# Gates of 64 more tokens placed by adding transfers instead of one-hot products

## The edit

Of block 1 the first 64 tokens (`SKIP`) now get their gates by adding transfers too. Those of its first six heads are issued in `mix_out`, between those of block 0; those of its last two heads are issued at the start of `peer`. The one-hot stage has 80 groups instead of 96 and 10 half batches instead of 12. The zeroed part of `sel` grows from two to three batches. The place of a number in `sel` is worked out in three operations of VectorE where there were five, and now for both blocks.

```diff
+SKIP = SELB
+LATE_STEPS = 2
...
-        zero = sb("zero", [P, 2 * P])
+        zero = sb("zero", [P, 2 * (P + SKIP)])
...
-                act.dma_start(sel[:, pairs, 0:P // SELB].rearrange("a i q two t -> a i (q two t)"),
-                              zero[:].unsqueeze(1).to_broadcast([P, KEYS // 4, 2 * P])).then_inc(sel_zeroed, 16)
+                act.dma_start(sel[:, pairs, 0:(P + SKIP) // SELB].rearrange("a i q two t -> a i (q two t)"),
+                              zero[:].unsqueeze(1).to_broadcast([P, KEYS // 4, 2 * (P + SKIP)])).then_inc(sel_zeroed, 16)
...
+    def scatter(self, nc, pool, sel, block, h, index):
+
+        rows = P if block == 0 else SKIP
+        done = self.scattered if block == 0 else self.half_scattered
+        need(pool, done, 16 * TOPK * h)
+        for k in range(TOPK):
+            at = block * P + h * TOPK + k
+            pool.indirect_dma_start(sel.rearrange("a i q two (t o) -> (a i q two t) o", o=1),
+                                    bass.IndirectOffsetOnAxis(ap=index[0:rows, k:k + 1], axis=0),
+                                    self.picks[D_GATE][0:rows, at:at + 1], None,
+                                    compute_op=ALU.add).then_inc(done, 16)
...
             for h in range(PH):
-                pool.wait_ge(R.routed, 2 * h + 1)
-                pool.wait_ge(R.gated, 2 * h + 1)
-                need(pool, R.scattered, 16 * TOPK * h)
-                for k in range(TOPK):
-                    pool.indirect_dma_start(...)
+                for block in range(2):
+                    if block == 0 or h < PH - LATE_STEPS:
+                        pool.wait_ge(R.routed, 2 * h + block + 1)
+                        pool.wait_ge(R.gated, 2 * h + block + 1)
+                        R.scatter(nc, pool, sel, block, h, sel_index[:, block, h, :])
             pool.wait_ge(R.scattered, 16 * TOPK * PH)
...
-                if unit_block(n) < DB - MB:
-                    own.now(route_experts(nc, dve, own, R, n, chosen[:]))
-                    own.step(nc.vector.tensor_scalar(half_u[:], chosen[:], 0.5, -0.25, ALU.mult, ALU.add))
-                    nc.vector.tensor_scalar(chosen[:], chosen[:], float(SELB), base[:], ALU.mult, ALU.add)
-                    own.hold()
-                    own.now(nc.vector.tensor_copy(half_f[:], half_u[:]))
-                    own.now(nc.vector.scalar_tensor_tensor(out=chosen[:], in0=half_f[:], scalar=float(PAIR - 2 * SELB),
-                                                           in1=chosen[:], op0=ALU.mult, op1=ALU.add))
-                    nc.vector.tensor_copy(sel_index[:, unit_head(n), :], chosen[:]).then_inc(R.routed, 1)
+                b, h = unit_block(n), unit_head(n)
+                if b < 2:
+                    rows = P if b == 0 else SKIP
+                    picked = chosen[:] if b == 0 else R.picks[D_CHOSEN][:, pick_place(n)]
+                    own.now(route_experts(nc, dve, own, R, n, picked))
+                    own.now(nc.vector.tensor_scalar(half_u[0:rows], picked[0:rows], 0.5, -0.25, ALU.mult, ALU.add))
+                    own.now(nc.vector.tensor_scalar(low[0:rows], picked[0:rows], float(SELB), base[0:rows, b:b + 1],
+                                                    ALU.mult, ALU.add))
+                    to = R.late_index[:, h - PH + LATE_STEPS, :] if b == 1 and h >= PH - LATE_STEPS else sel_index[:, b, h, :]
+                    nc.vector.scalar_tensor_tensor(out=to[0:rows], in0=half_u[0:rows], scalar=float(PAIR - 2 * SELB),
+                                                   in1=low[0:rows], op0=ALU.mult, op1=ALU.add).then_inc(R.routed, 1)
...
-        M_GROUPS = MB * P // 4
+        M_GROUPS = (MB * P - SKIP) // 4
         PER_BATCH = SELB // 4
-        HALVES = 2 * MB * P // SELB
-        LATE_PICKS = {40: 2}
+        HALVES = 2 * (MB * P - SKIP) // SELB
+        LATE_PICKS = {26: 2}
...
                 if x == HALVES - 2:
                     sp.wait_ge(pick_turned, MB)
+                    sp.wait_ge(R.half_scattered, 16 * TOPK * PH)
...
+            for h in range(PH - LATE_STEPS, PH):
+                R.scatter(nc, pool, sel, 1, h, R.late_index[:, h - PH + LATE_STEPS, :])
             for r in range(RING):
                 u_row(r)
```

More of the change, by code:

```diff
@@ L1143, in __init__ @@
             sem("best_ready"), sem("gates_ready"), sem("routed"), sem("gated"))
-        self.scattered = sem("scattered")
+        self.scattered, self.half_scattered = sem("scattered"), sem("half_scattered")
+        self.late_index = sb("late_index", [P, LATE_STEPS, TOPK], U32)
+    def scatter(self, nc, pool, sel, block, h, index):
[8 more added lines that the diff above has]
+                                    compute_op=ALU.add).then_inc(done, 16)
 D_CHOSEN, D_GATE, D_FIRST, D_SECOND = range(4)
@@ L1269, in mix_out @@
         base_u = sb("base_u", [P, 1], U32)
-        base = sb("base", [P, 1])
+        base = sb("base", [P, 2])
         chosen = sb("chosen", [P, TOPK])
+        low = sb("low", [P, TOPK])
         half_u = sb("half_u", [P, TOPK], U32)
-        half_f = sb("half_f", [P, TOPK])
-        sel_index = sb("sel_index", [P, PH, TOPK], U32)
+        sel_index = sb("sel_index", [P, 2, PH, TOPK], U32)
         ps_y = psum("ps_y", [P, 4, P])
@@ L1613, in _ @@
             own.now(nc.vector.tensor_copy(R.count[:], count_u[:]))
-            own.now(nc.vector.tensor_copy(base[:], base_u[:]))
-            own.now(nc.vector.tensor_scalar(base[SELB:P, :], base[SELB:P, :], float(SELB), None,
+            own.now(nc.vector.tensor_copy(base[:, 0:1], base_u[:]))
+            own.now(nc.vector.tensor_scalar(base[:, 1:2], base[:, 0:1], float(2 * P), None, ALU.add))
+            own.now(nc.vector.tensor_scalar(base[SELB:P, 0:1], base[SELB:P, 0:1], float(SELB), None,
                                             ALU.add))
@@ L1785, in _ @@
                 sp.wait_ge(staged, 2 * (PER_BATCH * (batch + 1) - 1) + hh + 1)
-                to = sel[:, hh * 32:(hh + 1) * 32, (DB - MB) * P // SELB + batch].rearrange("a i two t -> a i (two t)")
+                to = sel[:, hh * 32:(hh + 1) * 32, ((DB - MB) * P + SKIP) // SELB + batch].rearrange("a i two t -> a i (two t)")
                 parts = stage_parts(x % 4)
@@ L1945, in pick_copy @@
                 act.wait_ge(pick_turned, b + 1)
-                need(act, sel_made, (b - 1) * (P // 4))
+                need(act, sel_made, (b - 1) * (P // 4) - SKIP // 4)
                 nc.scalar.activation(pickedT[:, b % 2, 0:3], ps_t[:, 0:3, :], ACT.Copy)
@@ L1950, in hot_last @@
             def hot_last(j):
-                b, t = j // (P // 4), j % (P // 4) * 4 + 3
+                b, t = (4 * j + SKIP) // P, (4 * j + SKIP) % P + 3
                 act.wait_ge(pick_out, b + 1)
@@ L1999, in load_sel @@
                         act.wait_ge(sel_out[i], sel_stores(i))
+                    act.wait_ge(R.half_scattered, 16 * TOPK * PH)
                 need(act, h_made, 2 * (r - 1))
@@ L2085, in hot @@
             def hot(j):
-                b = j // (P // 4)
+                b, t = (4 * j + SKIP) // P, (4 * j + SKIP) % P
                 dve.wait_ge(pick_out, b + 1)
                 need(dve, sel_made, j - 1)
-                t = j % (P // 4) * 4
                 nc.vector.tensor_tensor(hot_a[j % 2], R.count[:].unsqueeze(1).to_broadcast([P, 4, KEYS]),
```

## The computation

```python
s = jnp.einsum('thpd,hpnd->thpn', q, sub_keys)
s_top, i_top = lax.top_k(s, 16)
cand = s_top[:, :, 0, :, None] + s_top[:, :, 1, None, :]
c_top, c_idx = lax.top_k(cand.reshape(t, 8, 256), 16)
expert = idx1 * 128 + idx2
gate = jax.nn.softmax(c_top, axis=-1)
hid = gelu(einsum('td,thkd->thk', x, u_table[expert])) * gate
out = einsum('thk,thkd->td', hid, v_table[expert])
```

## Where the time went without the edit

| | before |
|---|---|
| median of 3 runs | 3652.12 us |
| the profiled execution's own time | 3652.96 us |
| its span | 3651.2 us |
| PE busy | 3451.9 us (95%) |
| VectorE (DVE) busy | 2859.0 us (78%) |
| GpSimd (POOL) busy | 1435.0 us (39%) |
| one-hot products (L1885), first and last start | 1570.9 and 1728.4 us |
| adding transfers (L1571), first and last start | 1236.9 and 1510.4 us |

### Profiler output for the unedited kernel

How to read it: one execution, slowest core, us unless ns; L and a number is a source line. 1 busy time by engine, 2 the same in 40 slices (tenths; PEclk the granted TensorE clock), 3 DMA queues, 4 the chain that set the end, 5 groups by cost and what they waited for, 6 DMA issues and landing times.

```text
span 3651.2 us, 40048 instructions
## 1 busy us (share of the span) xinstructions
PE 3451.9 (95%) x11593; PEld 1982.2 (54%) x11593; DVE 2859.0 (78%) x6720; ACT 1058.7 (29%) x2649; POOL 1435.0 (39%) x1232
## 2 busy tenths in 40 slices
PE   7999989999997999667899999999999999999997
PEld 4666667777774665456444444444444444444443
DVE  2466676767773589989698888987898888888987
ACT  3233344444452222178121112111211112121212
POOL 1000000000001377400466666665566566665664
PEclk9999999999998999889999999999999999999999
DMA  3111022001103243245999999999999999999997
GB/s 111 30 36 35 0 65 74 23 25 32 34 0 136 51 89 59 34 132 171 388 385 372 395 389 387 379 384 354 391 375 385 384 394 383 377 392 382 383 375 297
DMA packets 313937, 829.66 MB, mean 227 GB/s; under 512 B 41504, under 2 KB 145056, under 8 KB 305056
## 3 DMA queue, kind: packets, MB, share of 16 engines
q0 software_dynamic: 165888, 537.01, 39.8%
q1 hardware_dynamic: 125104, 227.45, 17.2%
q10 hardware_dynamic: 22768, 63.18, 4.5%
HBM read 789.73 MB, written 37.81 MB: 227 GB/s over the span
## 4 chain that ended last, share of the span: by engine, by line
PE 48%; issue 4%; DVE 2%; DMA 1%; POOL 0%; ACT 0%; ACTq 0%; DVEq 0%; POOLq 0%
PE peer_ps_o L1917 24%; PE peer_ps_d L1904 22%; PE peer_ps_q L1845 2%; DMA peer_vr<-in_v_rows,peer_index 1%; DVE peer_mt L2090 0%; DVE peer_mt L2094 0%; DVE Y L2130 0%; DMA peer_ur<-in_u_rows,peer_index 0%; PE peer_ps_s L1855 0%; DVE Y L2147 0%; POOL peer_ur L1813 0%; DVE peer_ur L2119 0%; POOL peer_vr L1820 0%; DVE route_hit L1211 0%; DVE peer_chosen L1213 0%
## 5 line engine op out<-in xcount | busy, mean ns | idle before, releaser
L1813 POOL DMA_INDIRECT peer_ur<-in_u_rows,peer_index x512 | 560.9, 1095 | 625.1 <-DVE peer_ur L2119 394.9
L1820 POOL DMA_INDIRECT peer_vr<-in_v_rows,peer_index x512 | 601.8, 1175 | 323.1 <-issue 150.9
L2130 DVE SCALAR_TENSOR_TENSOR Y<-peer_vr,peer_hid,Y 128x1024 f32<-128x1024 f32 x512 | 657.0, 1283 | 82.4 <-DMA peer_vr<-in_v_rows,peer_index 82.3
L2119 DVE SCALAR_TENSOR_TENSOR peer_ur<-peer_ur,Y 128x1024 f32<-128x1024 f32 x512 | 627.4, 1225 | 13.4 <-DMA peer_ur<-in_u_rows,peer_index 11.5
L1904 PE MATMUL peer_ps_d<-hnT,route_ut 128*128 128x512 f32 x1376 | 598.5, 592 | 0.0
L1917 PE MATMUL peer_ps_o<-peer_va,Y 128*128 128x512 f32 x1024 | 447.5, 597 | 13.2 <-DVE Y L2106 13.2
L1917 PE MATMUL peer_ps_o<-hnT,Y 128*128 128x512 f32 x1024 | 442.1, 592 | 0.0
L1904 PEld LDWEIGHTS peer_ps_d<-hnT,route_ut 128*128 128x128 f32 x1376 | 261.3, 190 | 327.7 <-issue 327.6
L1917 PEld LDWEIGHTS peer_ps_o<-peer_va,Y 128*128 128x128 f32 x1024 | 196.2, 192 | 256.0 <-issue 238.3
L1917 PEld LDWEIGHTS peer_ps_o<-hnT,Y 128*128 128x128 f32 x1024 | 193.5, 190 | 238.2 <-issue 238.2
L1904 PE MATMUL peer_ps_d<-hnT,peer_ut 128*128 128x512 f32 x672 | 295.2, 592 | 0.0
(11 more groups left out here) (321 smaller groups left out, 4924.4 us busy)
## 6 DMA issues: line engine op xcount, KB each, us to landing
route_ut<-in_u_cols SPq DMA_DIRECT2D x86, 512.0 KB
peer_va<-in_v_cols SPq DMA_DIRECT2D x16, 2048.0 KB
peer_mt<-sel ACTq DMA_DIRECT2D x64, 512.0 KB
hnT<-in_v_cols SPq DMA_DIRECT2D x16, 2048.0 KB
peer_ut<-in_u_cols SPq DMA_DIRECT2D x42, 512.0 KB
route_wk<-in_w_route ACTq DMA_DIRECT2D x14, 1024.0 KB
hnT<-in_w_route SPq DMA_DIRECT2D x9, 1024.0 KB
route_wk<-in_w_route SPq DMA_DIRECT2D x9, 1024.0 KB
```

The costliest lines, as they stand in the source:

```text
L1813: pool.indirect_dma_start(ur[:, r % RING, :], None, u_rows, bass.IndirectOffsetOnAxis(ap=index[:, r // TOPK % 4, r % TOPK:r % TOPK + 1], a ...
L1820: pool.indirect_dma_start(vr[:, r % RING, :], None, v_rows, bass.IndirectOffsetOnAxis(ap=index[:, r // TOPK % 4, r % TOPK:r % TOPK + 1], a ...
L2119: nc.vector.scalar_tensor_tensor(out=ur[:, s, :], in0=ur[:, s, :], scalar=1.0, in1=Y[:, b, D:MIX], op0=ALU.mult, op1=ALU.mult, accum_out=d ...
L2130: nc.vector.scalar_tensor_tensor(out=hb, in0=vr[:, s, :], scalar=hid[:, c:c + 1], in1=hb, op0=ALU.mult, op1=ALU.add).then_inc(comb_done, 1)
```

## A guess before measuring

GpSimd's adding transfers were to bound the projection stage, ending about 1618 us where the next stage had begun at 1568.4 us: about 50 us of waiting less 23 us won, +27 us. Likeliest 3670 us, somewhat under that sum; range 3626 to 3715 us.

## On the chip

Run time went up by 2.3%.

The changed kernel takes 3738.74 us, the median of 6 runs (3734.04 to 3739.61 us), against 3652.46 us before (median of 6 runs). The ratio is 1.0233, 95% interval 1.0221 to 1.0246: it is 86 us slower. The profiled execution has a span of 3734.9 us, 83.7 us more than before.

What follows compares the result with a forecast made beforehand.

Steps and rivals of the forecast that it cites:

- The direction and the mechanism: End of projection stage: GpSimd's added transfers make the other engines wait about 50 us, less 23 us won; slower, chance 0.49.
- the price of a 64-row transfer: Projection stage, GpSimd: 1.05 us estimated plus 0.30 us to the next, so 96 added transfers cost 130 us.
- its 1618 us: Predicted end of GpSimd's projection-stage work: about 1488 us for the 128 old transfers, plus 130 us for 96 added.
- the +27 us: Whole kernel: the middle sum, about 50 us of waiting at the projection stage's end less 23 us won.
- cheap transfers: Rival: 64-row transfers at 0.5 us plus 0.30 us gap, GpSimd ends at 1565 us, kernel 3629 us; faster had chance 0.36.
- The dearest case: Projection stage: 64-row transfers cost the same as 128-row ones, GpSimd ends at 1676 us, kernel some 3735 us.
- The 23 us of the one-hot groups: Expert stage: 16 groups fewer at 1.42 us each, paced by VectorE's wide comparison, take 23 us off the path.
- VectorE's own changes cancel: Two operations fewer for eight heads, three more for eight others, each some 0.2 us, in time GpSimd covers.
- the 32 late transfers fit: Expert stage: 32 added transfers, some 43 us, fit beside the one-hot groups, as GpSimd stood idle to 1614.5 us.

## Afterwards

### Why the prediction was wrong

**Main cause.** The expert stage can't start before GpSimd is through with its adding transfers. The 96 added ones made GpSimd end at 1662.0 us, where VectorE, the last of the others, ended at 1572.4 us and then stood for 97.4 us. That wait, with the 7 us by which they came to it later and less the 20 us won behind it in the one-hot stage (16 groups of TensorE's one-hot products fewer), makes up the loss: the dense loop started 84.5 us later, and the kernel takes 3738.7 us against 3652.5 us. Without the added transfers the kernel took 3638.9 us, with half of them 3652.0 us, with all 3738.7 us.

**The direction and the mechanism were right.** The forecast was that GpSimd's added transfers outlast the projection stage and that the join at its end makes all others wait, with 23 us given back by 16 groups fewer. It was held with a chance of 0.49 for slower, against 0.36 for faster. The join is shown twice: with half the transfers the wait at it went from 97.4 to 10.8 us, and without them to 0.33 us.

**The step that failed is the price of a 64-row transfer.** The prediction took 1.05 us, an estimate between half of the 128-row price and all of it, and 0.30 us to the next. Measured, while no other engine worked, are 1.42 us and 0.30 us, and 1.54 us for 128 rows. With the rows of each added transfer halved to 32 it was 1.32 us and the kernel took 3727.3 us, 11 us less; with half as many added transfers of 64 rows it took 3652.0 us, 87 us less. From 64 to 128 rows adds 0.12 us, 0.002 us per row, so that nearly all of the price is paid once per transfer. The Trainium skill's page "DMA: Bandwidth & Descriptors", in the section on the anatomy of a DMA of the GpSimd path, says that many descriptors can be emitted before their incremental cost shows; the steps of 0.10 and 0.12 us agree with that. The same section puts the fixed cost of a transfer mostly into completion and not into setup. In a long row of transfers completion did not add up here: GpSimd waited 2.2 us in all for landings between its transfers, and what filled the time was its own 1.42 us or more for each.

The term by the measured price: the 96 transfers of 64 rows took 1.51 us on average over the stage, and with 0.30 us to the next that is 96 x 1.81 = 174 us where the prediction had 130 us. These 44 us are the whole distance from its 1618 us to the 1662 us of the trace (what it had wrong of the start, of the landings and of the 128-row transfers cancels), and most of the 58 us that the sum fell short by. As a check on the whole stage, 224 transfers held GpSimd 352.6 us, 1.574 us each, and 224 x 1.874 = 420 us from 1239.5 us gives 1659 us.

**A small term was left out.** From the end of GpSimd's last transfer to VectorE's first operation of the expert stage 7.8 us pass (1662.0 to 1669.8 us), and 6.6 us with half the transfers (1577.4 to 1584.0 us). Only 1.4 us of the 7.8 are left for the wait for the last landing; 5.9 us are the drain, the item in GpSimd's queue ahead of the join (1663.6 to 1669.5 us), which took 1.0 us in the kernel before. The sum had nothing for either. With these 8 us, the 44 us, 3 us because the sum counted from 1568.4 and not from VectorE's start at 1565.5 us, and 3 us less won in the one-hot stage, the +27 us that the prediction's sum gave become +85 us, and the dense loop started 84.5 us later. The stated 3670 us was another 9 us below the sum, for the chance of cheap transfers.

**The dearest case had been named.** If 64 rows cost what 128 rows do, the prediction gave some 3735 us, yet its range ended at 3715 us. The profile before had no row on how the price depends on rows. The range should have reached that case, since only an assumed proportion to the rows spoke against it. That this case came within 4 us of the measured 3738.7 us is partly luck: its end of GpSimd's work, 1676 us, was 14 us too late, and the terms that it lacked (8 us behind the last transfer, 3 us in the start of the stage, 3 us in the one-hot stage) make up just these 14 us.

**The 23 us of the one-hot groups** were near: the stage became 20.0 us shorter, 1.25 us per group dropped and not 1.42.

**That VectorE's own changes cancel** didn't hold. The other engines reached the join 7.2 us later than before. Of that 1.5 us are from the stage before, where GpSimd's first operation after the join moved from 1127.9 to 1129.4 us; TensorE stood there 7.8 instead of 4.3 us behind ScalarE's queue at the larger zeroing transfers, whose landing took 26.9 instead of 19.5 us. The other 5.7 us arose in the projection stage. VectorE's operations that work out the places in `sel` are busy 11.1 us in sum where they were 8.8 us, which explains 2.3 us; what made the rest wasn't isolated. With the added transfers left out the same two parts were 3.5 and 2.9 us, so most of the delay stands without the transfers, and how it splits differs by 2 to 3 us between the two profiles. In the changed kernel only the 2.6 us by which GpSimd's first transfer started later (1239.5 against 1236.9 us) reached the join; without the transfers the whole delay is seen, and the gain was 13.5 us and not 20.

**That the 32 late transfers fit** was right. With their gaps they took 59 us, not 43, and the dense loop still began 8.0 us after the last one-hot product, as it did before (8.1 us). But there was less room than it seemed: with the added transfers of five heads, not two, issued in the expert stage these 80 took 161 us, ended 19 us after the last one-hot product, held the last stores back, and the kernel took 3696.2 us.

### What to carry to other kernels

Cost indirect transfers like these, of single numbers in up to 128 rows, by their number and not by their rows: read the length of one and its gap from the profile, and take the whole length for a smaller one unless a row shows otherwise. An engine that seems to have room sets the end of a stage once its queue is longer than the others', so compare the end of its queue with the end of the stage and not its busy share: GpSimd's share rose only from 39% to 44% of the span. Work moved behind a join isn't free if something else there waits for it; follow whoever waits on its last semaphore.

### What was unexpected of the hardware

Adding transfers held GpSimd longer while the other engines worked. Counted from the timeline of the changed kernel, 38 of the 176 transfers issued from 1239 to 1573 us, while VectorE was working, took more than 1.6 us (up to 2.4 us); of the 47 issued between 1574 and 1660 us, while VectorE, TensorE and ScalarE stood, none did. Of the 38 long ones 31 overlap in time with VectorE's second wide product of a head (L1226, 128 rows of 864 elements, two inputs), of the other 138 only 15; a longer transfer also overlaps more by chance. The Trainium skill's page "SBUF — State Buffer", in the section on who interferes with whom, says that GpSimd and certain operations of VectorE exclude each other from a shared port; the trace agrees with such a lock but no run here isolates it.

A row gather of 128 rows held GpSimd for 0.94 us where an adding transfer of 128 single numbers held it for 1.54 us. The number of rows is the same and the gathered bytes are a thousand times more, so the price isn't one of bytes. The drain in GpSimd's queue at the end of the projection stage grew with the transfers issued in that stage: 1.0 us with 128 of them (the kernel before, and the changed one without the added transfers), 4.1 and 4.6 us with 176 (five heads issued in the expert stage, half of the added transfers), 5.9 and 7.2 us with 224 (the changed kernel, and with 32 rows in each added transfer). What it waits for isn't shown.

TensorE's granted clock stood at 0.50 of full speed, the 1.2 GHz level, from 1600 to 1672 us, while it waited at the join and ran next to nothing. In the two stretches of 30 us before, with 12.5 and 1.2 us busy, it was 0.59 and 0.58 on average. It was 0.85 on average from 1672 to 1700 us, with TensorE busy for 21.4 of 28 us, then 0.86 and 0.90, and 1.00, the 2.4 GHz level, from 1800 to 1830 us. Before the change the one-hot stage ran at 0.90, 0.86, 0.90 and 1.00 in turn, so the clock sets the two kernels apart only in its first 30 us or so.
